# Expert rows on consecutive partitions, shifted by quarter, and four tile orders in place of two

### What does this kernel compute?

```python
# hmoe, for every token t of 320
p_grp = softmax(t @ w_grp); g_sel = argmax(p_grp); g_w = max(p_grp)
le_g = (t @ w_exp) of group g_sel                      # 8 experts
top_v, top_i = top_k(softmax(le_g), 2); top_v /= sum(top_v)
combine = g_w * top_v, at the two chosen experts
hid = einsum('nd,edf->nef', t, w_ein)                  # 1024 -> 512 for each expert
a, b = split(hid, 2)
act = silu(a) * b * combine
out = einsum('nef,efd->nd', act, w_eout)               # 256 -> 1024
```

### What does the change do?

A slot's number within its tile has 7 bits. Before, slot s of a quarter stood on partition 4 (s % 8) + s // 8 of that quarter. Now it stands on partition s XOR 0, 8, 4 or 12, by the quarter. The order in which the four logical quarters take the physical ones was one of two, by the pair's lowest bit; now it is one of four, by its two lowest bits. For that DVE does two more small operations each time that it computes the slots.

```diff
@@ tiles_of(p), TensorE
                 turn = CAP * (p % 2)
                 if 3 <= p < PAIRS:
+                    turn ^= 32 * (p // 2 % 2)
                     return [(r ^ turn, 32, r // HEAVY) for r in range(0, P, 32)]
                 return [(turn, CAP, 0), (CAP - turn, CAP, 1)]
@@ slot_of(), VectorE
-            lowi, highi, turni = whole_i[:, 0:8], whole_i[:, 8:16], whole_i[:, 16:24]
+            lowi, highi, turni, quarter = (whole_i[:, 8 * k:8 * k + 8] for k in range(4))
 
             def slot_of():
 
                 ve.tensor_scalar(turni, index[:, :], 1, CAP, ALU.logical_shift_right, ALU.bitwise_and)
+                ve.tensor_scalar(quarter, index[:, :], 3, 32, ALU.logical_shift_right, ALU.bitwise_and)
                 link(ve.tensor_scalar(lowi, index[:, :], P - 1, None, ALU.bitwise_and))
                 link(ve.tensor_tensor(lowi, lowi, turni, ALU.bitwise_xor))
+                link(ve.tensor_tensor(lowi, lowi, quarter, ALU.bitwise_xor))
                 link(ve.tensor_scalar(highi, index[:, :], 7, None, ALU.logical_shift_right))
                 link(ve.tensor_copy(low[R], lowi))
                 link(ve.tensor_copy(high[R], highi))
@@ constants(), on the host
-    c[:, C_PLACE:C_PLACE + P] = (r // 32 * 32 + r % 4 * 8 + r % 32 // 4)[None, :]
+    c[:, C_PLACE:C_PLACE + P] = (r // 32 * 32 + (r % 32 ^ np.array([0, 8, 4, 12])[r // 32]))[None, :]
```

### What did one profiled run look like?

The page is one execution under the profiler, slowest core; times in us unless marked ns, Lnnn a source line. Parts: engine busy times, 40 slices in busy tenths (PEclk is TensorE's granted clock), DMA queues, the critical chain, the costliest instruction groups (busy, mean ns, idle before and its releaser), DMA issues.

```text
span 757.8 us, 12459 instructions
## 1 busy us (share of the span) xinstructions
PE 699.0 (92%) x4612; PEld 386.2 (51%) x4612; DVE 288.4 (38%) x897; ACT 171.6 (23%) x410; POOL 89.7 (12%) x137
## 2 busy tenths in 40 slices
PE   4999999999999999899998999999999987878884
PEld 1756666458765665454555766574333322222332
DVE  1653333610102787664531332485411211111246
ACT  0214344112101554322241000421110101100102
POOL 4101000003400334110000000011212111112000
PEclk9899999999999999999999999999999999999997
DMA  8999996717344963899999991618999999999961
GB/s 262 394 401 424 379 354 231 302 52 275 112 163 171 357 255 112 318 363 393 392 375 385 421 427 50 242 51 327 420 417 417 418 420 417 419 419 418 419 216 69
DMA packets 61412, 236.07 MB, mean 312 GB/s; under 512 B 9637, under 2 KB 19502, under 8 KB 46437
## 3 DMA queue, kind: packets, MB, share of 16 engines
q1 hardware_dynamic: 51428, 218.41, 73.4%
q0 software_dynamic: 6752, 15.39, 5.6%
q10 hardware_dynamic: 3168, 1.44, 0.8%
HBM read 230.52 MB, written 19.14 MB: 329 GB/s over the span
## 4 chain that ended last, share of the span: by engine, by line
PE 69%; SPq 13%; DMA 9%; DVE 5%; issue 2%; ACTq 1%; ACT 1%; DVEq 0%; POOLq 0%
PE bank L634 14%; SPq L485 7%; PE bank L1164 6%; PE bank L1056 5%; PE bank L1040 5%; SPq L504 4%; DMA arena<-in_w_eout 4%; PE bank L1186 3%; PE bank L684 3%; PE bank L561 3%; PE bank L764 2%; PE bank L586 2%; PE bank L988 2%; PE bank L595 2%; PE bank L901 2%
## 5 line engine op out<-in xcount | busy, mean ns | idle before, releaser
L1164 PE MATMUL bank<-arena 128*32 128x512 f32 (+1 forms) x928 | 116.4, 603 | 15.7 <-DMA arena<-in_w_ein 14.5
L634 PE MATMUL bank<-arena 128*128 128x320 f32 x384 | 106.6, 433 | 1.0 <-DVE arena L1543 1.0
L634 PEld LDWEIGHTS bank<-arena 128*128 128x128 f32 x384 | 71.6, 189 | 35.5 <-issue 6.4
L1164 PEld LDWEIGHTS bank<-arena 128*32 128x32 f32 (+1 forms) x928 | 32.4, 114 | 88.1 <-issue 66.7
L1186 PE MATMUL bank<-arena 128*32 128x512 f32 (+1 forms) x464 | 58.3, 595 | 7.0 <-DMA arena<-in_w_eout 6.6
L2024 DVE COPY arena<-bank 128x512 f32<-128x512 f32 x14 | 9.7, 691 | 106.2 <-PE bank L1127 106.2
L1480 ACT ACTIVATE arena<-bank 128x256 f32<-128x256 f32 x16 | 6.2, 385 | 154.2 <-PE bank L1164 154.2
L1186 PEld LDWEIGHTS bank<-arena 128*32 128x32 f32 (+1 forms) x464 | 15.6, 112 | 38.8 <-issue 30.1
L1295 ACT ACTIVATE arena<-bank 32x320 f32<-32x320 f32 x60 | 25.7, 428 | 41.7 <-PE bank L634 41.2
L1056 PE MATMUL bank<-arena 128*128 128x320 f32 x128 | 35.0, 433 | 0.0
L1040 PE MATMUL bank<-arena 128*128 128x320 f32 x128 | 34.8, 432 | 0.0
(11 more groups left out here) (416 smaller groups left out, 1026.8 us busy)
## 6 DMA issues: line engine op xcount, KB each, us to landing
arena<-in_w_ein SPq DMA_DIRECT2D x52, 1024.0 KB, 25.4
arena<-in_w_eout SPq DMA_DIRECT2D x26, 1024.0 KB, 26.6
arena<-in_w_ada SPq DMA_DIRECT2D x12, 2048.0 KB, 12.0
arena<-in_w_in SPq DMA_DIRECT2D x10, 2048.0 KB, 8.8
arena<-in_k_pages SPq DMA_DIRECT2D x64, 320.0 KB, 6.2
arena<-in_v_pages SPq DMA_DIRECT2D x64, 320.0 KB, 8.8
arena<-in_w_ein SPq DMA_DIRECT2D x3, 4096.0 KB, 22.0
arena<-in_w_eout SPq DMA_DIRECT2D x3, 2048.0 KB, 14.4
```

The costliest lines, as they stand in the source:

```text
L634: m = mm(banks[c % 4][:, 0:N], ring[q][:, k, P * (c % 4):P * (c % 4 + 1)], hT[:, k, :], start=(k == 0), stop=(k == KD - 1))
L1164: m = mm(banks[2 + p % 2][r:r + n, :], xeT[p % 2][:, k, r:r + n], wi2[p % 3][:, e, k, :], start=(k == 0), stop=(k == KD - 1))
```

### How fast was the old version?

| what | value |
|---|---|
| median of 3 runs | 762.08 us (761.9 to 768.54) |
| profiled execution, its own time | 759.53 us |
| its span | 757.8 us |
| PE, PEld busy | 699.0 us (92%), 386.2 us (51%) |
| DVE, ACT, POOL busy | 288.4, 171.6, 89.7 us |
| hardware queue q1 | 51428 packets, 218.41 MB, 73.4% of 16 engines' span |
| software queue q0 (the indirect transfers are on it) | 6752 packets, 15.39 MB, 5.6% |
| expert weights `in_w_ein`, sorted pairs | 52 issues of 1024 KB, median 25.4 us to landing |
| expert weights `in_w_eout`, sorted pairs | 26 issues of 1024 KB, median 26.6 us to landing |
| indirect gathers, indirect scatters | 15, median 9.9 us to landing; 14, median 8.3 us |

### Did it help?

The kernel now needs 0.57% more time.

| what | before | after |
|---|---|---|
| median of 20 runs | 761.88 us | 766.19 us |
| profiled execution, its own time | 759.53 us | 765.3 us |
| its span | 757.8 us | 763.6 us |
| PE, DVE, ACT, POOL busy | 699.0, 288.4, 171.6, 89.7 us | 698.7, 288.7, 171.9, 89.9 us |
| hardware queue q1 | 218.41 MB, 73.4% | 218.41 MB, 73.3% |

The ratio is 1.0057, with a 95% interval of 1.0042 to 1.0072: the change costs 4.3 us (3.2 to 5.5). Bytes, packets and busy times are as before. The loss is time in which the DMA engines are not all at work.

A forecast was written before the change was run, and what follows sets the result against it. The prediction took the DMA engines to limit the expert stage, with the stage's end bounding the gain. Its sum was 762.1 - 3.2 + 0.2 = 759.1 us, with a range of 755.0 to 763.0.

The forecast's parts named there:

- the DMA engines limit the expert stage: Expert stage, 540 to 720 us: DMA busy share 1.02 at 419 GB/s, PE busy for 158.92 of 180 us.
- only the balance of rows among engines changes: Expert stage: bytes and matmuls stay; only the partitions holding filled rows of indirect gathers and scatters move.
- this shows at the end of the stage: From 720 to 734.4 us: fewer rows on the fullest engine shorten the last scatter, 7.55 us, and row loads, 11.26 us.
- the dealing of partitions to engines: Indirect gathers and scatters: partitions dealt to sixteen engines in turn, old places using only four; about 6 us of lag.
- gain of 3.2 us: End of the expert stage: time saved by evener engines, taken as 3.2 us, with at most 4.8 or 3.1 there.
- share of 0.80: DMA share from 720 to 734.4 us, at 280 GB/s; full engines would need 9.6 us by bytes, 11.3 by share.
- 0.2 us put down for the two DVE operations: Ahead of the expert order, for which the weight stream waits 11.7 us: two added operations, one chained, cost 0.2 us.
- rival with blocks of eight partitions: Engines dealt eight neighbouring partitions: consecutive rows bunch, tail lengthens some 2.5 us, about 764.8 us; no separate chance given.
- average of 20 rows for an expert: Expert stage: 640 chosen rows for 32 experts, 20 each on average, used in arguing how rows fall on engines.

### Why was the prediction wrong?

The main cause of the loss is the new places of the rows. Each run of four neighbouring partitions of an indirect gather or scatter is moved by the same DMA engine, and partitions 0 to 63 share eight of the sixteen engines, 64 to 127 the other eight; this dealing was inferred from seven layouts of the same rows. The old places put an expert's consecutive rows four partitions apart, so on different engines. The new ones put four in a row on one engine, and a small expert with 3 to 12 rows then loads one to three engines in all. Over 15 gathers and 14 scatters the fullest engine goes from 90 to 121 rows of 4 KB at a mean of 74.4. The 31 rows more, at an estimated 0.156 us each (4 KB at a sixteenth of 419 GB/s), are 4.8 us. The traces have the stage 4.45 us longer, from the matmuls on its first rows to the first matmuls on the added output rows, and the kernel takes 4.3 us more. At the end of the weight stream only eight DMA packets were under way at a time, from 722 to 725 us, where before there were never fewer than 12 until the output rows were loaded. With the new places alone, without the new tile orders, the fullest engine has 140 rows and the kernel took 6.3 us more than before (3.9 to 8.7; the stage was 7.92 us longer in its trace). With the tile orders and the DVE operations alone it took the time of before (ratio 0.9986, interval 0.9958 to 1.0015; the stage 0.39 us longer).

Point by point:

- The prediction said that the DMA engines limit the expert stage, and that was right. Their share is 1.02 at 419 GB/s from 540 to 720 us in both kernels, and TensorE had slack.
- It said that only the balance of rows among engines changes and that this shows at the end of the stage. That was right. The engines' share from 724 to 728 us is 0.95 before and 0.48 after, with the same bytes in all.
- The step that failed is the dealing of partitions to engines. The prediction let partitions go to the sixteen engines in turn, said that no row showed it, and took a gain of 3.2 us from it. By that deal the old places were the bad ones and the new ones good. It is the other way about. The fullest engine would have lost 53 rows by that deal, and it gained 31; the kernel became 4.3 us slower. Three more layouts came near what runs of four give (+7.8, -0.6 and +5.0 us): +6.3 us (3.9 to 8.7) for the new places alone, -2.7 us (-4.7 to -0.7) for consecutive rows shifted by four partitions from pair to pair, +5.7 us (3.7 to 7.9) for the old places with the expert with many rows always in the first three quarters. The Trainium skill, "DMA: Bandwidth & Descriptors", section "The descriptor swizzle", deals a 1 MiB transfer to 128 partitions in such runs of four, with partitions 0 to 63 on engines 0 to 7 and the others on engines 8 to 15. These runs agree for indirect transfers with most rows skipped: in the change and five other layouts the stage differed from before by +4.45, +7.92, +0.39, -1.00, +5.26 and +10.07 us, where this dealing gives +4.8, +7.8, 0, -0.6, +5.0 and +11.9 us.
- The gain of 3.2 us was bounded by the share of 0.80 that the DMA engines have in the last 14.4 us of the stage before. That this hole can be closed in part is shown by the kernel that shifts consecutive rows by the pair: the engines stayed at 1.00 and 1.02 from 720 to 728 us, and it was 1.0 us better by the trace, 2.7 us (0.7 to 4.7) by the ratio. The change went the other way: 0.77 over 16.0 us.
- The 0.2 us put down for the two DVE operations was not on the path. Counted from the start of the matmuls on the first rows, the operation that writes the order of the experts started 0.27 us later (8.37 us and not 8.10) and ended 0.02 us later (8.54 and 8.52), and the weight queue's wait for it was 11.7 us in both kernels. The first sorted weights start only after another wait, for TensorE's matmuls on the first pair, at 512.28 us before and 513.61 after, which is 12.86 and 12.87 us on the same count. A wait that is named with 11.7 us need not be the last one before the work.
- The rival with blocks of eight partitions, at 764.8 us, had the right side and 2.7 of the 4.3 us, but by a mechanism that the runs put out. It gives 13.1 us where the expert with many rows always has the first three quarters; 5.7 us (3.7 to 7.9) was measured. It gives 3.7 us for the new places alone, against 6.3 us (3.9 to 8.7).
- The average of 20 rows for an expert hid that the sorted pairs go from 67 and 3 rows to 13 and 12. Seven of the thirteen large experts fill one quarter or two, and a full quarter is even under any places; the rows beyond full quarters make the difference. The half of the partitions matters as much as the place in it: one tile order in place of two, with the old places, cost the 5.7 us by itself.

What stays open is why the new places with one tile order, 76 rows more than before on the fullest engine, made the stage 10.07 us longer where the count gives 11.9. The dealing itself was not seen engine by engine, as the traces don't name a packet's engine.

### What carries over to other kernels?

Where a stage is bound by the DMA engines and sparse indirect transfers run beside it, count the rows that each engine gets over the whole stage, with the real index counts and the dealing in runs of four partitions, and compare the fullest with the mean; the excess times a row's time came within 0.4 us of what the end of this stage cost in its traces, up to 50 rows more than before. Spread consecutive filled rows four partitions apart, or shift the start by four partitions from one transfer to the next, and alternate the halves of the partitions. An assumed partition-to-engine map decides the sign of such a change, so settle it first, by a layout on which the maps differ.

### What did the runs show of the hardware?

Skipped rows of an indirect transfer cost little: 1191 packets of 4 KB and 2985 of 4 bytes ran on the software queue from 500 us on, in each of the seven kernels. The median packet of 4 KB took 159 ns, that of 4 bytes 9 ns, and the count of the 4 KB rows alone comes near the loss.

Rows that bunch on an engine within one transfer were harmless as long as the engines changed from transfer to transfer. With consecutive rows in runs of four on one engine in every transfer, shifted by the pair, the kernel was as fast as before or faster (ratio 0.9965, 0.9938 to 0.9991). In the full change the lag did not show in the engines' share from 540 to 720 us either, 1.02 as before, but only when the weight stream ended.

TensorE's granted clock went to its lower level, 1.2 GHz, behind the stage in some of the executions, after a stretch in which the engine had been partly idle. That stretch alone does not tell when: the kernel before was busy for 2.46 us from 732 to 736 us and stayed at 1.00. With the tile orders alone these are the stretches:

```profile
732.00:736.00 4.00, 2.07 (x19) 1.27 (x12) 2.29 (x3) 0.69 (x1) 0.00 (x0) 0.97 0.16 59
736.00:740.00 4.00, 3.35 (x15) 2.45 (x15) 0.74 (x1) 0.00 (x0) 0.00 (x0) 0.50 0.00 0
```

The same twelve matmuls took 2.34 us there and 1.44 us in the kernels before and after, and the part behind them 22.7 us of the span where before has 20.9. This is why the distance from the first rows' matmuls, by which the stages of the kernels are compared, ends where these matmuls start. It goes with a part of the spread between a kernel's executions: in the kernel after, the four with the lowest mean granted clock, 0.983 to 0.985, took 768.9 to 770.0 us, and the six at 0.990 or more took 762.9 to 765.5 us.
